# Row transposes of the pre-norms moved from TensorE to SyncE's transposing transfers

### What is the reference?

```python
def rms_norm(x, g):
    xf = x.astype(jnp.float32)
    y = xf * lax.rsqrt(jnp.mean(xf * xf, axis=-1, keepdims=True) + EPS)
    return (y * g.astype(jnp.float32)).astype(x.dtype)

def decoder_layer(x, lp, mk, mv, conv_buf, h0, swa_cache):
    x = x + 0.5 * rms_norm(swiglu(rms_norm(x, lp['ln_ffn1_pre']), lp['w_ffn1_in'], lp['w_ffn1_out']), lp['ln_ffn1_post'])
    xn = rms_norm(x, lp['ln_mix_pre'])
    q_swa, k_swa, v_swa, q_mem, x_rnn, g_rnn = jnp.split(xn @ lp['w_in'], IN_SPLITS, axis=-1)
    ...
    o = jnp.concatenate([o_swa, o_mem, o_rnn], axis=-1) @ lp['w_out']
    x = x + rms_norm(o, lp['ln_mix_post'])
    x = x + 0.5 * rms_norm(swiglu(rms_norm(x, lp['ln_ffn2_pre']), lp['w_ffn2_in'], lp['w_ffn2_out']), lp['ln_ffn2_post'])
    return x, nk, nv, new_conv, h_last
```

### What was edited?

For blocks of 128 rows of f2 (all tiles), mx (from tile 1) and f1 (from tile 2), 84 of 98, TensorE's transposes and the use of `psb` are left out. At the point where the row is scaled, and behind that point's slab loads, SyncE waits for the scaled row and for the last reader of the buffer of `xnT`, and issues a transposing transfer from `xn` into `xnT`. VectorE waits for the transfer at the point where it waited for TensorE, and multiplies `xnT` by the norm vector in place. ScalarE writes an `xn` buffer again once the transfer out of it is done.

```diff
+    def by_dma(kind, ti, s):
+
+        return ti != S and (kind == "f2" or (kind == "mx" and ti > 0) or (kind == "f1" and ti > 1))
+
+    def xnT_before(kind, ti):
+
+        uses = list(XBUF)
+        n = uses.index((kind, ti))
+        k, t = [u for u in uses[:n] if XBUF[u] == XBUF[kind, ti]][-1]
+        if k == "mem":
+            return proj_mm, ("mem", 3)
+        return (proj_mm, (("g", 1), t)) if k == "mx" else (up_mm, (0 if k == "f1" else 1, t, NFC - 1))
+
...
             no = pre_no(key)
+            if by_dma(*key):
+                return
             banks.claim(pe, "psb", (xnT_done, key))
...
             old = pre_before(key, 2)
-            if old:
+            if old and by_dma(*old):
+                tr_in[no % 2].wait_ge(act, old)
+            elif old:
                 tr_mm.wait_ge(act, old)
...
-            i = dve.tensor_tensor(out=dst, in0=psb[:].rearrange("p (k c) -> p k c", k=8)[:, :, 0:pn], in1=gain, op=ALU.mult)
+            if by_dma(*key):
+                tr_in[pre_no(key) % 2].wait_ge(dve, key)
+                i = dve.tensor_tensor(out=dst, in0=dst, in1=gain, op=ALU.mult)
+            else:
+                tr_mm.wait_ge(dve, key)
+                i = dve.tensor_tensor(out=dst, in0=psb[:].rearrange("p (k c) -> p k c", k=8)[:, :, 0:pn], in1=gain, op=ALU.mult)
             xnT_done.then_inc(i, key)
...
+        def transpose(kind, ti, s):
+
+            key = (kind, ti, s)
+            no = pre_no(key)
+            last, event = xnT_before(kind, ti)
+            last.wait_ge(sp, event)
+            xn_done.wait_ge(sp, key)
+            tr_in[no % 2].then_inc(sp.dma_start_transpose(out=xnT[XBUF[kind, ti]][:, :, s * 128:(s + 1) * 128], in_=xn[no % 2][:]), key, 16)
+
...
             transfers(p)
             for key in XS_AT.get(p, ()):
                 load_xs(*key)
+            for ev in AT[p]:
+                if ev[0] == "px" and by_dma(*ev[1:]):
+                    transpose(*ev[1:])
```

More of the change, by code:

```diff
@@ L204, in emit @@
     tr_mm = sig("tr_mm")
+    tr_in = [sig("tr_in%d" % i) for i in range(2)]
     xnT_done = sig("xnT_done")
@@ L1239, in take_xnT @@
             key = (kind, ti, s)
-            tr_mm.wait_ge(dve, key)
             pn = rows(ti)
```

### Where does the old version spend its time?

How to read it: one execution, slowest core, us unless ns; L and a number is a source line. 1 busy time by engine, 2 the same in 40 slices (tenths; PEclk the granted TensorE clock), 3 DMA queues, 4 the chain that set the end, 5 groups by cost and what they waited for, 6 DMA issues and landing times.

```text
span 2654.9 us, 40494 instructions; the slowest of 8 cores (2637.8 to 2654.9 us)
## 1 busy us (share of the span) xinstructions
PE 2422.9 (91%) x13725; PEld 1134.0 (43%) x13725; DVE 1192.5 (45%) x2039; ACT 995.4 (37%) x2041; POOL 216.3 (8%) x535
## 2 busy tenths in 40 slices
PE   5846968789999999999999999999999999999898
PEld 2413423444444444444444444444444444444343
DVE  1102444322564546456454546455454546456422
ACT  2113533421354434355334524354334524355311
POOL 2101102101002000010001000010001000100100
PEclk9968989899999999999999999999999999999999
DMA  9999876657533427164545427254634436343441
GB/s 196 219 218 198 132 228 116 155 175 207 199 112 127 159 104 246 65 214 152 172 160 158 177 88 257 82 200 143 202 124 152 163 102 244 111 144 112 143 142 59
DMA packets 115032, 421.78 MB, mean 159 GB/s; under 512 B 14672, under 2 KB 15600, under 8 KB 114448
## 3 DMA queue, kind: packets, MB, share of 16 engines
q1 hardware_dynamic: 103904, 371.18, 40.8%
q0 software_dynamic: 10208, 46.14, 12.1%
q10 hardware_dynamic: 720, 1.87, 0.3%
HBM read 419.32 MB, written 59.51 MB: 180 GB/s over the span
## 4 chain that ended last, share of the span: by engine, by line
PE 81%; DMA 4%; ACT 4%; another core or an unknown queue 4%; issue 3%; DVE 2%; POOL 1%; SPq 0%; ACTq 0%; DVEq 0%; POOLq 0%
PE ps L754 41%; PE ps L789 23%; PE ps L861 5%; PE ps L832 4%; PE psb L539 2%; DMA ring<-w_ffn_in 2%; PE psb L579 1%; PE ps L558 1%; ACT P L986 1%; PE ps L594 1%; PE ps L807 1%; ACT xn L962 1%; ACT junk L949 1%; DMA scr_m<-ring 1%
## 5 line engine op out<-in xcount | busy, mean ns | idle before, releaser
L754 PE MATMUL ps<-xnT,ring 128*128 128x512 bf16 x5632 | 1269.5, 382 | 37.7 <-DMA ring<-scr_i 18.9
L754 PEld LDWEIGHTS ps<-xnT,ring 128*128 128x128 bf16 x5632 | 539.1, 98 | 684.0 <-issue 79.3
L789 PE MATMUL ps<-ring,gT 128*128 128x512 bf16 x2816 | 628.5, 381 | 36.6 <-DMA ring<-w_ffn_out 36.6
L789 PEld LDWEIGHTS ps<-ring,gT 128*128 128x128 bf16 x2816 | 271.7, 98 | 364.3 <-issue 51.7
L1145 ACT ACTIVATE th<-ps 128x512 f32<-128x512 f32 x286 | 171.4, 599 | 500.7 <-PE ps L754 488.5
L1458 DVE SCALAR_TENSOR_TENSOR th<-th,ps 128x512 f32<-128x512 f32 x286 | 196.5, 687 | 326.2 <-ACT th L1145 325.4
L972 ACT ACTIVATE junk<-ps 128x1024 bf16<-128x1024 f32 (+1 forms) x99 | 101.3, 1023 | 479.5 <-PE ps L789 386.5
L1260 DVE TENSOR_TENSOR tmp<-ps,gpost 128x1024 f32<-128x1024 f32 (+1 forms) x99 | 121.0, 1222 | 333.6 <-ACT junk L972 330.2
L1462 DVE SCALAR_TENSOR_TENSOR gT<-th,ps 128x512 bf16<-128x512 f32 x286 | 196.8, 688 | 75.5 <-PE ps L754 56.7
L986 ACT ACTIVATE P<-ps,soft 128x256 bf16<-128x256 f32 (+1 forms) x384 | 175.9, 472 | 117.3 <-PE psb L579 48.6
L1570 POOL TENSOR_TENSOR small<-small,cols 128x1 f32<-128x1 f32 (+1 forms) x200 | 40.3, 202 | 2157.1 <-ACT junk L972 1474.1
(11 more groups left out here) (188 smaller groups left out, 1464.6 us busy)
## 6 DMA issues: line engine op xcount, KB each, us to landing
ring<-scr_i SPq DMA_DIRECT2D x330, 512.0 KB, 7.1
ring<-scr_o SPq DMA_DIRECT2D x154, 512.0 KB, 4.2
ring<-scr_m SPq DMA_DIRECT2D x42, 512.0 KB, 6.9
x_res<-x_prompt SPq DMA_DIRECT2D x32, 512.0 KB, 8.6
y_prompt<-x_res SPq DMA_DIRECT2D x32, 512.0 KB, 3.0
xs<-x_prompt SPq DMA_DIRECT2D x28, 512.0 KB, 5.5
ring<-scr_z SPq DMA_DIRECT2D x28, 512.0 KB, 4.3
ring<-w_ffn_in POOLq DMA_DIRECT2D x22, 512.0 KB, 39.4
```

The lines of the kernel that those rows point to most:

```text
L754: m = pe.matmul(ps[:, b, :], lhsT=slab(ti, p)[:, kc % 4, k:k + 128], rhs=buf[:, kc, :], start=kc == 0, stop=kc == 7)
L789: m = pe.matmul(ps[:, b, :], lhsT=gT[:, fc, s * 128:(s + 1) * 128], rhs=slab(ti, p)[:, fc % 2, half * 512:(half + 1) * 512], start=fc == 0 ...
```

### What were the times without the change?

| | |
|---|---|
| time, median of 3 runs | 2744.45 us (2650.1 to 2763.42) |
| profiled execution, its own time | 2656.39 us |
| span of its slowest core | 2654.9 us (cores 2637.8 to 2654.9) |
| TensorE matmuls busy | 2422.9 us, 91% |
| VectorE, ScalarE, GpSimd busy | 45%, 37%, 8% |
| row transposes, TensorE | 808 matmuls, 65.1 us busy |
| multiply by the norm vector, VectorE | 98 times, 1222 ns each |
| post-norm of a block, VectorE | 1222 ns out of PSUM, then 1285 ns into the residual |
| chain that ended last | PE 81%, DMA 4%, ACT 4% |
| stretch 1418 to 1442 us: DMA share, rate, TensorE clock | 0.77, 204 GB/s, 1.00 |
| stretch 1442 to 1468 us: DMA share, rate, TensorE clock | 0.89, 293 GB/s, 0.93 |

### What was expected?

TensorE, busy 91% of the span, was taken to bound the kernel. A loss of 5 to 12 us in each of seven turns, about 60 us on the profiled 2656, gave 2715 us, 8 times in 10 between 2620 and 2815.

### Faster or slower?

New time over old: 1.0221, so slower.

The changed kernel is slower: 1.0221 times the time before, 95% interval 1.0182 to 1.0259; that it is slower is clear, whether by more than 2% is not. Its median is 2719.52 us (2708.03 to 3049.65), its profiled execution took 2709.48 us against 2656.39 us, and the spans of the slowest cores are 2707.9 and 2654.9 us. Some executions of every kernel here have one die at a lower clock; that is why the median before, 2744.45 us, lies so far above its profiled execution, and the ratios leave such executions out.

The account below looks back on a forecast made before the run.

Parts of the forecast that it names:

- VectorE's standing: Mix output: VectorE, working in order, waits for the third mix row and does not empty the mix output's banks meanwhile.
- the fourth block: Mix output's fourth output tile, without a bank of its own: at 1437 before, it must wait until about 1448.
- the rows' place behind the slabs in SyncE's order: Third mix row's transfer stands behind six and then five slabs, landing at about 1445, the fourth row right behind it.
- The drain: Slab reload after ffn_out: 5.77 MB at 204 to 293 GB/s drains in 20 to 28 us.
- 12 us later: Projections wait for the fourth mix row until about 1453, 12 us later than before.
- 4 us because TensorE no longer stops for the first ffn2 row: After the mix output: some 4 us of the lateness come back, as TensorE no longer stops for that row.
- 5 us of matmul time elsewhere: Transposes taken off TensorE elsewhere: 5 us of matmul time set against the lateness.
- a lower clock: TensorE after the longer idle: lower clock, no size of its own, included in a loss of 5 to 12 us a turn.
- the forecast 60: Whole kernel: 5 to 12 us lost in each of seven turns, about 60 us on the profiled 2656.
- The prediction's strongest rival: Small transfers pass queued slabs, land within some 5 us: about 2590 us; faster by over 2% was given 0.18.
- The gain of the other side: If transfers landed unnoticed, seven turns of about 11 us would be saved: near 2580 us; not expected.

### Why was the prediction right in its mechanism and wrong in its sum?

**The cause of the loss.** The third and fourth row of the mix norm are transposed while eleven slabs, 5.77 MB, are being reloaded into the places that the ffn1 output has just released. In the turn read most closely (tile 4) the third row's transposing transfer landed 19.0 us after the end of that output, and VectorE, in order, stood at that row with the emptying of the mix-output banks behind it. TensorE waited 11.2 us ahead of its fourth mix-output block, 77 us in seven turns, and began it at half the full clock (1.2 GHz). With only these 14 transfers and all else as before the kernel took 1.026 times the time; with these 14 put back on TensorE and the other 70 left as transfers, 1.0017 times. That is the main cause of the 53 us that the profiled execution took longer, shown from both sides.

**What the prediction had right.** It named the rows, the slabs, VectorE's standing and the fourth block, and it put the lateness down to the rows' place behind the slabs in SyncE's order. The packets bear that out: in the 9.5 us after the third row's transfer was issued only slabs moved, at 404 GB/s, and the row's first packet started at 1765.6 us, when the slabs were nearly through. The drain was taken at 204 to 293 GB/s; around 1758 it ran at 408, so the row landed some 3 us sooner than forecast.

**The step that failed: what comes back, and the time it is added to.** The prediction let the projections start 12 us later in each turn, gave back 4 us because TensorE no longer stops for the first ffn2 row and 5 us of matmul time elsewhere, and with a lower clock, which it did not price, came to 5 to 12 us a turn. Its own terms leave 3 us, so the clock stood for 2 to 9 us without a working. In tile 4 the projections started 10.1 us later than before, of which the lower clock made 2.5 us (the fourth block took 6.07 us instead of 3.62). Of the 4 us nothing came back there: from the end of the mix output to the first ffn2 matmul it was 27.2 us after and 27.3 before. TensorE no longer stopped for the row, but it now waited for ScalarE's copy into `kT`, 14.1 us in six turns. The projections' line, before and after (its idle time stands last):

```profile
L861 PE MATMUL ps<-xnT,ring 128*128 128x512 bf16 x704 | 168.6, 395 | 5.0 <-DMA ring<-w_in 5.0
L877 PE MATMUL ps<-xnT,ring 128*128 128x512 bf16 x683 | 166.0, 398 | 22.0 <-ACT kT L1183 14.1
```

In tiles 2 and 5 nothing came back either; only tile 6 had the full 4 us. In place of the 5 us of matmul time the feed-forward stretches between became 2.7 us shorter (six transposes of 0.45 us); a turn's other six transposes lie between the ffn1 output and the first ffn2 matmul and are in the figures above. Lateness and give-back were both put too high, so that the net loss of 53 us stands near the forecast 60 in part by luck. And the sum started from the profiled execution's 2656 us, not from the median of 2744 us that stands in the table as the time before: set against that median, 2715 us says 1% faster, where the ratio measured is 1.0221.

**The other side: would the transfers pass the slabs?** The prediction's strongest rival had small transfers pass the queued slabs and land within 5 us. In SyncE's queue, in the turn read, they did not. With the transfers issued from ScalarE's queue, which holds no slabs, the third row still landed 18.9 us after the end of the ffn1 output, against 19.0, and the fourth block waited 11.15 us against 11.20. There the packets of the two queues ran in turn, 807 and 808 in 8 us. A row has 64 packets for each of the 16 engines; with a slab packet of 0.16 us ahead of each that is some 10 us by estimate, and the row's packets took 11.0, from 1801.4 to 1812.4. The Trainium skill, "DMA: Bandwidth & Descriptors", section "Rules for kernel authors", says that spreading DMAs over issuing engines does not help bandwidth, since all run on the same 16 DMA engines and interleave; this trace agrees, by these packets and waits. The same skill page, section "Queues, rings and completion order", has another rule that could make a row late: a completion's semaphore write lands only behind all earlier writes of that DMA engine, across its queues. Here it can stand for 1.5 us at most, from the row's last packet at 1812.4 to its landing at 1813.9.

Moving the burst does help the rows that it is moved away from. With the reload issued behind the two mix rows these landed in 4.6 and 3.1 us, but the first ffn2 row then stood behind the slabs, TensorE waited 10.2 us for it, and the kernel took 1.026 times the time before. With the projection slabs between the two mix rows and the ffn2 slabs behind all six rows, the transfers of the turn looked at landed in 3.0 to 6.4 us, and the steady stretches from ffn1 to ffn2 fell to 41.6 to 43.0 us, from 54 to 55 in the changed kernel and 45 to 47 before.

**The gain of the other side was also put too high.** If the transfers landed unnoticed, 11 us a turn and 2580 us were forecast. With the projection slabs between the two mix rows and the ffn2 slabs behind all six the steady turns gained 3 to 6 us over the kernel before, and the whole kernel, 2670 us in one execution, nothing. With the 14 late transfers back on TensorE, 70 row transposes less left the time where it was: what most turns gained, 2.7 us in the ffn stretches and 0.2 to 1.4 us in the mix stretches, two places took back. Tile 3, where cache copies of 2 MB lengthen the burst, lost 12.5 us, and the stretch after the last tile's mix output, where no projections hide four transfers, 10.4 us; in the changed kernel that last stretch lost only 2.4 us, and why it was more here is open.

**VectorE's order is part of the price.** With VectorE's multiplies of the two mix rows moved behind the post-norms, and the rows landing as late as ever, the stretch from ffn1 to ffn2 fell from 54.9 to 46.7 us in tile 4. The ratio was 1.016 instead of 1.022, a difference inside the intervals.

### What carries over to other kernels?

Before moving work from a busy engine to DMA, look up what the DMA engines carry in those very microseconds, not their mean share: here 5.77 MB sat exactly under two of a turn's twelve transfers, and those two cost all of the loss. Behind the bulk loads in one queue the small transfer came after all of them, and in another queue it took turns with them and was no sooner; keeping the bulk loads out of the stretch helped, as far as their own deadlines allowed. When a sum is written down, price every term of it, the clock too, and say which time before it starts from. And where an engine waits in order for something that may be late, put behind that wait only what may be late too.

### What did the runs show of the hardware that was not expected?

In one queue a 256 KB transposing transfer was moved after the eleven 512 KB slabs issued ahead of it: none of its packets went in 9.5 us, while 934 slab packets did. From a queue of its own, with no slabs in it, its packets of 256 bytes took turns with those of the slabs' queue (808 to 807 in 8 us), and it landed no sooner.

The issue of a transposing transfer occupies its engine's queue for 1.23 us alone, but up to 12.7 us on SyncE beside the slabs and up to 11.1 us on ScalarE (core 4 of the run from its queue), whose activations stand behind it. Transfers of 256 KB land 3.0 us after issue at best.

TensorE's granted clock went from 1.00 (2.4 GHz) to 0.50 (1.2 GHz) in the 11 us wait and was 0.50 for the first 4 us of matmuls after it. Shorter idle times did it too: after 3.6 us (with the slabs issued apart from the rows) and 7.8 us (with the two multiplies moved back) the first eight projection matmuls took 3.02 and 3.57 us, at a granted clock of 0.60 and 0.50 in those stretches, against 1.89 us at 1.00 in the kernel before. The Trainium skill, "TensorE: Matmul & The Clock Gate", section "Part 1: The HAM clock gate", describes a gate that sets the clock by how busy TensorE is; the granted clock of these stretches agrees.
